# Sparse-attention stage of a decoder step: filler matmuls taken out, and the place of the logit reads inside the threshold search changed

**Trace summary.** The page is one execution under the profiler, slowest core; times in us unless marked ns, Lnnn a source line. Parts: engine busy times, 40 slices in busy tenths (PEclk is TensorE's granted clock), DMA queues, the critical chain, the costliest instruction groups (busy, mean ns, idle before and its releaser), DMA issues. The chain is left out here.

```text
span 7260.1 us, 105451 instructions
## 1 busy us (share of the span) xinstructions
PE 6443.9 (89%) x37472; PEld 3955.7 (54%) x37472; DVE 4370.1 (60%) x12559; ACT 3313.8 (46%) x4692; POOL 798.3 (11%) x1319
## 2 busy tenths in 40 slices
PE   6999998889999999999999999978999699999970
PEld 2888886234444444444444445656555366766650
DVE  1555554688888888888888888553666610101017
ACT  1555554445666666556666655512333121222125
POOL 0111110000000000000000000001111133333335
PEclk9999998999999999999999999978999799999985
DMA  6121111000000000000000000034333288888878
GB/s 212 43 48 45 43 45 29 8 6 4 8 8 5 7 5 6 7 7 8 4 7 8 8 7 7 12 130 152 102 103 99 81 320 324 329 333 334 321 293 313
DMA packets 282044, 695.22 MB, mean 96 GB/s; under 512 B 105301, under 2 KB 151381, under 8 KB 241652
## 3 DMA queue, kind: packets, MB, share of 16 engines
q0 software_dynamic: 68256, 424.70, 15.8%
q1 hardware_dynamic: 210176, 251.94, 10.6%
q10 hardware_dynamic: 3190, 13.05, 0.5%
HBM read 552.03 MB, written 137.70 MB: 95 GB/s over the span
## 5 line engine op out<-in xcount | busy, mean ns | idle before, releaser
L879 ACT ACTIVATE at_relu<-at_pD 128x1024 f32<-128x1024 f32 (+3 forms) x515 | 493.5, 958 | 777.0 <-PE at_pD L960 774.1
L1154 DVE CUSTOM_DVE_ANT_0 at_sm<-at_pS,at_drop 128x512 f32<-128x512 f32 (+3 forms) x1136 | 723.0, 645 | 183.8 <-PE at_pS L949 182.4
L1088 DVE TENSOR_SCALAR at_hit<-at_digit,at_delta,at_low 128x2176 int16<-128x2176 int16 (+29 forms) x930 | 769.2, 860 | 30.0 <-ACT at_digit L862 14.3
L949 PE MATMUL at_pS<-keep_KT,at_q 64*128 64x512 f32 (+3 forms) x2304 | 624.4, 619 | 120.5 <-DVE at_mx L1154 117.5
L910 ACT ACTIVATE at_pt_sb<-at_pT 128x1024 f32<-128x1024 f32 (+2 forms) x576 | 548.4, 952 | 381.4 <-PE at_pT L980 380.9
L980 PEld LDWEIGHTS at_pT<-keep_ident,at_sm 128*128 128x128 f32 x4224 | 464.9, 143 | 386.4 <-issue 357.6
L1094 DVE SCALAR_TENSOR_TENSOR at_hit<-at_hit 128x544 int32<-128x544 int32 (+29 forms) x930 | 660.7, 740 | 4.0
L980 PE MATMUL at_pT<-keep_ident,at_sm 128*128 128x128 f32 x4224 | 593.1, 282 | 4.8 <-DVE at_out L1177 3.1
L991 PE MATMUL at_pO<-at_pt_sb,keep_V 128*64 128x128 f32 x8448 | 595.7, 282 | 0.4 <-ACT at_oT L904 0.4
L960 PE MATMUL at_pD<-keep_IKT,at_iq 32*128 32x512 f32 (+3 forms) x2060 | 564.4, 625 | 29.2 <-ACT at_relu L879 28.6
L2182 DVE TENSOR_TENSOR ex_gu<-ex_pg,ex_sg 128x256 f32<-128x256 f32 x96 | 40.8, 425 | 883.6 <-ACT ex_sg L2164 883.6
(11 more groups left out here) (457 smaller groups left out, 10033.9 us busy)
## 6 DMA issues: line engine op xcount, KB each, us to landing
scratch_ys<-ex_y SPq DMA_DIRECT2D x96, 512.0 KB, 2.6
scratch_x<-mx_x SPq DMA_DIRECT2D x33, 512.0 KB, 6.5
scratch_h<-mx_h SPq DMA_DIRECT2D x33, 512.0 KB, 2.6
cb_x<-scratch_x SPq DMA_DIRECT2D x33, 512.0 KB, 5.6
pj_x<-in_x_prompt SPq DMA_DIRECT2D x32, 512.0 KB, 3.5
mx_x<-in_x_prompt SPq DMA_DIRECT2D x32, 512.0 KB, 5.8
out_y_prompt<-cb_out SPq DMA_DIRECT2D x32, 512.0 KB, 4.7
scratch_qT<-pj_qT SPq DMA_DIRECT2D x33, 384.0 KB, 2.5
```

The source lines that it names most:

```text
L949: last = e.matmul(pS[:, kv, 0:w], Q[rows, t % 4, p, :], KT[rows, c * CUT:c * CUT + w], start=True, stop=True)
L1088: ch.then(e.tensor_scalar(hit[:, used(t, 0, L(t))], digit[:, used(t, 0, L(t))], dlt[:, x], low[:, x], ALU.subtract, ALU.is_ge))
L1154: e.tensor_tensor_reduce(sm[:, kv, at:at + w], pS[:, kv, 0:w], gone, HD ** -0.5, NEG, ALU.subtract, ALU.max, mx[:, pair(t, p) % 2, kv, c:c ...
```

**Timings so far.**

| | before |
|---|---|
| time, median of 3 (lowest to highest) | 7255.54 us (7254.58 to 7267.61) |
| the profiled execution's own time / its span | 7261.91 us / 7260.1 us |
| TensorE matmul busy (PE) | 6443.9 us, 89% of the span |
| VectorE busy (DVE) | 4370.1 us, 60% |
| ScalarE busy (ACT) | 3313.8 us, 46% |
| mean granted clock of TensorE | 0.947 |
| filler matmuls into the dot buffer (line 1006) | 1406 instructions, 563.2 us busy |

**Task.**

```python
def indexer_scores(iq, iw, ik):          # 8 indexer heads of width 32
    dots = jnp.einsum('nqhd,nsd->nqhs', iq, ik).astype(jnp.float32) * IDX_HEAD_DIM ** -0.5
    return jnp.einsum('nqh,nqhs->nqs', iw.astype(jnp.float32), jax.nn.relu(dots))

def prompt_attention(q, k, v, iq, iw, ik):   # blocks of 128 queries
    ...
        scores = indexer_scores(iqb, iwb, ik)
        scores = jnp.where((key_pos[None, :] <= qpos[:, None])[None], scores, -jnp.inf)
        _, idx = lax.top_k(scores, n_sel)    # n_sel = 256
        return selected_attention(qb, gather_rows(k, idx), gather_rows(v, idx), valid)
    # selected_attention: softmax(q k^T / 8) v, 8 query heads on 2 key/value heads
```

**Patch.** The filler products are gone, with the model of the load that sized them. In a search pass over two blocks, the first place for a logit read (after the two compares) is gone, so that the first read of the beat comes after the counts and the second after the operation that follows; in a pass over one block the places are as before.

```diff
@@ in phase_attend
-        FILL = 0.7
...
-        fills = []
-        ARRAY = 4 / 2.4e3
...
-        for beat in beats:
-            v = sum(2 * (0.24 + VECTOR * width(t, c)) for t, p, c in beat.get("qk", [])) + 0.5 * len(beat.get("norm", []))
...
-            fills.append(int(max(0.0, FILL * max(v, a) - pe) / ARRAY))
-
         with nc.Block() as block:
@@ TensorE
-                def keep_busy(columns, dotted):
-                    if columns < 32:
-                        return
-                    if dotted >= TWO:
-                        wait(e, s["relu"], dotted)
-                    for at in range(0, columns, CUT):
-                        e.matmul((pD if dotted >= TWO else pT)[:, 0, 0:min(CUT, columns - at)], ident, KT[:, 0:min(CUT, columns - at)], start=True, stop=True)
-
-                turns = unloads = dotted = 0
-                for beat, columns in zip(beats, fills):
+                turns = unloads = 0
+                for beat in beats:
                     for one in beat.get("qk", []):
                         logits(*one)
                     sums = list(beat.get("wsum", []))
-                    keep_busy(columns, dotted)
-                    dotted += len(beat.get("dot", []))
                     for one in beat.get("dot", []):
@@ VectorE, search
                         ch.then(e.tensor_scalar(hit[:, used(t, 0, L(t))], digit[:, used(t, 0, L(t))], dlt[:, x], low[:, x], ALU.subtract, ALU.is_ge))
-                    fill()
+                    if len(tiles) == 1:
+                        fill()
                     ch.ready()
```

More of the change, by code:

```diff
@@ L701, in phase_attend @@
         PIECES = [("signs", 0), ("flip", 0), ("pack", 0)] + [("pass", i) for i in range(1, 16)] + [("spread", 0), ("build", 0), ("repack", 0)] + [("pass", i) for i in range(16, 32)] + [("rest", 0), ("need", 0)]
-        VECTOR, SCALAR = 1.042e-3, 0.834e-3
-        LOAD = {"signs": (0, 1), "flip": (0.5, 0), "pack": (0, 1), "repack": (0, 1), "rest": (0, 1), "need": (0, 0), "spread": (0, 1), "build": (1, 0), "equal": (0.5, 0), "under": (0, 1), "scan": (2, 0), "excess": (1, 0), "scale": (0.25, 0)}
         parts = lambda t, n: [(a, min(a + n, L(t))) for a in range(0, L(t), n)]
         beats = []
-        fills = []
-        ARRAY = 4 / 2.4e3
         def due(b, what, unit):
```

**Predicted.** The prediction took VectorE, 84% busy in the attention body, as the engine with the most needed work. Its terms, 107 + 10 - 25 = 92 us saved, gave 7165 us, range 7060 to 7360.

**After the run.** Run time went up by 0.71%.

| | before | after |
|---|---|---|
| time, median | 7257.8 us | 7311.6 us |
| ratio, 95% interval | | 1.0071 [1.0056, 1.0086] |
| span of the profiled execution | 7260.1 us | 7314.0 us |
| TensorE / VectorE busy | 6443.9 / 4370.1 us | 6049.1 / 4400.6 us |
| mean granted clock | 0.947 | 0.893 |

The account below looks back on a forecast made before the run.

Parts of the forecast that it names:

- The moved read adds no work: In search passes, the moved logit read was said to run later by the length of the counts; priced at nothing.
- The logits are more surely there: At the moved read, logits were expected to be ready more surely because it runs after the counts; given nothing.
- the buffer comes free at much the same moment: At the moved read, the logit buffer was expected to be released about when it was before; given nothing.
- Half of the 213.7 us of waits on TensorE come back: Attention body, 1700 to 4300 us: removing filler halves VectorE's waits for logits and transposed output, gaining about 107 us.
- 25 us lost to the clock: Attention body: TensorE at 77% busy would have stretches at 1.2 GHz, mostly while VectorE is slower, costing 25 us.
- The ramp gives little: Before 1700 us, removing filler gains only 10 us, since VectorE's search is already 75% busy there.
- The strongest other side, 7470 us: Attention stage: clock at 1.2 GHz for much of it, products and the 213.7 us of waits double; about 7470 us.

**Why the prediction was wrong.**

It forecast 7165 us, faster than the 7255.5 of before; the kernel took 7311.6 (1.0071 [1.0056, 1.0086]). The main cause of the measured loss is the part of the change that the forecast priced at nothing, the moved reads: with the reads moved alone and the fillers kept, the kernel took 7282.7 against 7255.3 us (1.0033 [1.0022, 1.0045]). Removing the fillers alone took 7270.3 us (1.0018 [1.0005, 1.0031]), a loss instead of the forecast gain. Together they make 0.51% of the 0.71%; whether the remaining 0.20% is an interaction or the uncertainty of three ratios is open.

Of the distance to the forecast the larger part is the gain that did not come: its sum was 92 us down and the kernel came out 54 us up, 146 us apart. The fillers make 107 of these (92 down in the forecast, 15 up when they were removed alone), the reads 27, and about 11 are open.

**"The moved read adds no work."** This step failed, and the description under it was wrong too: the removed place behind the update of the lower bound was overlooked, so that the reads were thought to stand behind the counts and behind the next operation. In a pass over two blocks they stand behind `whole` and `count`, the two small operations of about 160 ns that follow the update (`low`); in a pass over one block the second stands behind `whole`.

- Moving a read hides no more latency. Each read fills one gap of about 35 ns between dependent operations, wherever it stands. In the trace of before, 118 of those gaps are left open behind the compare, 118 behind `low`, 558 behind `whole` and 558 behind `count`; after, 396, 558, 118 and 280. The sum is 1352 both times.
- It adds a cost. A read has waits of its own (on the logits, the transposes and the mask), for which the queue runs a wait instruction of 50 ns ahead of it. Behind the compare, and behind the equally short `low` and `count`, this instruction is over half a microsecond or more before the read starts (medians 1.39, 1.72 and 0.52 us). `whole` itself has to wait for the result ahead of it, and behind `whole` the wait instruction begins only 14 ns after `whole` has started; the read starts 84 ns after it (medians of 437 reads). It thus starts 20 instead of 84 ns before the end of the operation ahead of it: 28 us over 440 reads. VectorE's busy time rose by 30 us with the moved reads, whether the fillers were there or not, and fell by 33 us when the waits were issued ahead of the small operations. That gave back 12 of the 27 us by the medians (1.0021 [1.0006, 1.0036], an interval that overlaps that of the moved reads alone).
- "The logits are more surely there" held, "the buffer comes free at much the same moment" did not: with the reads moved alone VectorE waited 172.0 us for the logits instead of 184.6, but TensorE waited 150.6 us for the reads instead of 117.5, and VectorE 133.5 us for the transposed output instead of 112.4. How much of the cost this makes is not shown.

**"Half of the 213.7 us of waits on TensorE come back."** This step failed: a wait that TensorE ends is not a wait that the filler causes. In the kernel before, VectorE waited 297.0 us on TensorE in the stage, and a filler ran in 9 of them; in nearly all of the others TensorE was at products that are needed (111 us the logits themselves, 79 us value products, 38 us transposes). With the fillers out, TensorE's idle time in front of the logits grew from 117.5 to 358.1 us, and VectorE's waits grew to 328.5 us (in an execution of 7293.6 us, one of the longest of that kernel). Filler can also delay later products indirectly, which such a count doesn't see; but whatever that was worth, the balance with the fillers out was a loss. The traces hint at such a gain: after the first two search steps, the 337 search passes in which the kernel without fillers had the clock at 2.4 GHz throughout were together 24.8 us shorter than the same passes before, and the other 158 were 62.0 us longer. That is no proof, because in a pass with long waits TensorE also idles more, and what is cause there stays open.

**"25 us lost to the clock."** The clock itself was foreseen: 0.88 in the body, against 0.87 in the stretch that the estimate leaned on. Its price was taken as smaller than the gain, and the gain was not there. With the fillers out, 98 of the 328.5 us in which VectorE waited on TensorE passed at 1.2 GHz, against 27 of 297.0. A 512-column logit product took a median of 0.59 us at 2.4 GHz and 1.06 us at 1.2 GHz, a 128-column value product 0.27 and 0.42 us; by these ratios 25 to 32 of the 71 us between them (an estimate) are what the products took longer, and the waits grew by 31.5 us. This fits, but no run isolated the clock: it is read from traces and not shown by an experiment. Over the twelve executions without fillers time and clock go together (7250.0 us at 0.903, 7294.1 at 0.897), but they do so in the kernel before too (7239.3 at 0.949, 7277.0 at 0.945), and that does not tell which one sets the other. Nor does the mean clock of a stretch tell its price: in four of the steps (blocks 28 to 25 searched) the kernel without fillers ran at 0.85 to 0.94 and lost nothing, in the four that follow at 0.83 to 0.91 and lost 33 us.

**"The ramp gives little."** This held. The first two search steps took 307.8 us before and 304.7 after, with the clock at 0.93 and 0.61: the lower clock cost nothing there. Only in the trace with the fillers out and the reads as before did the scoring ahead of these steps end later, by 9.9 us (last section).

**The strongest other side, 7470 us.** It named the right direction for the wrong amount: it doubled all waits on TensorE, and they grew by a tenth (297.0 to 328.5 us with the fillers out). The direction was in part luck, since half of the measured loss came from the moved reads, which it does not contain; nor did the products double at 1.2 GHz (0.59 to 1.06 us and 0.27 to 0.42 us).

**What to carry to other kernels.**

Before pricing the removal of work from an engine, look at what that engine runs during the waits that it ends; its busy share says nothing on that. An independent instruction with semaphore waits of its own is badly placed right behind a short operation that has itself just waited for a result; behind a long one, or behind a short one whose inputs had been ready for a while, the same waits cost nothing here. Read a diff's removed lines one by one: the line that was overlooked here took away the place behind `low`, where a read cost nothing extra (no run removed that line alone).

**What the hardware showed that was not expected.**

- VectorE's queue deals with the additional waits of an instruction in one of its own, here one for each of 1136 reads (minimum, median and maximum in ns, first and last start):

```profile
L1119 DVEq EVENT_SEMAPHORE  x1136: 21/50/2722, 1628.8 to 4768.1; - x190
```

  It delayed the read by 64 ns behind `whole`, an operation of about 170 ns that waits for the result ahead of it, and by nothing behind a long compare or behind `low` and `count`, which are as short. The Trainium skill, in "Perfetto Trace Analysis" (Identifying Dependency Chains), says that instructions that wait for several engines may get such an instruction in front; this trace agrees. The Trainium skill, in "VectorE: DVE Perf Modes" (The DRAIN you can't avoid), found that a semaphore after each of eight copies costs nothing; no run here repeats that case, and what cost time here is another, an additional wait ahead of an instruction.
- The clock can differ between two executions even where the instructions are the same. In the first scoring step, which has neither reads nor a search yet, the two kernels without fillers have the same work. After the change:

```profile
1236.00:1262.00 26.00, 18.37 (x96) 4.01 (x92) 0.00 (x0) 13.31 (x16) 2.34 (x4) 0.72 0.14 26
1262.00:1289.00 27.00, 19.83 (x128) 5.17 (x128) 0.29 (x1) 14.99 (x22) 0.61 (x1) 0.81 0.03 5
1289.00:1316.00 27.00, 15.38 (x104) 3.74 (x104) 6.34 (x16) 20.87 (x22) 0.62 (x1) 0.86 0.07 15
```

  and with the fillers out and the reads as before:

```profile
1236.00:1262.00 26.00, 19.92 (x76) 4.02 (x76) 0.00 (x0) 11.13 (x13) 2.33 (x4) 0.50 0.14 25
1262.00:1289.00 27.00, 22.07 (x104) 5.18 (x104) 0.29 (x1) 11.63 (x17) 0.61 (x1) 0.50 0.04 5
1289.00:1316.00 27.00, 18.21 (x136) 4.52 (x132) 0.29 (x1) 17.92 (x20) 0.62 (x1) 0.97 0.07 15
```

  The second stayed at 1.2 GHz (0.50) for more than 50 us, and its first search pass came 9.9 us later (1325.8 against 1315.9 us). At about 0.8 the step took no longer than with the fillers before, whose first pass also came at 1315.9 us. The Trainium skill, in "TensorE: Matmul & The Clock Gate" (Part 1), has the low clock as the resting state that activity lifts; these rows agree in so far as the levels are 0.50 and 1.00 and the kernels without fillers get the higher one less.
